# Moving the issue of the experts' down weights from SyncE to ScalarE's DMA queue in a two-layer decoder trunk

### What does this kernel compute?

```python
def expert_block(args):
    xblk, e = args
    h = jax.nn.silu(xblk @ w_gate[e]) * (xblk @ w_up[e])   # (256, 1024) @ (1024, 512), twice
    return h @ w_down[e]                                   # (256, 512) @ (512, 1024)

for i in range(DEPTH):
    h = h + mixer_i(rms_norm(h, g_mix[i]))
    h = h + hier_moe(rms_norm(h, g_ffn[i]), ...)           # all 32 experts
    gate = sigmoid(rms_norm(h, g_ple[i]) @ ple_w_gate[i])
    h = h + gate * (p[i] @ ple_w_proj[i])
```

### What was edited?

SyncE issues only gate and up for all experts from the third on (and down for the first expert of a layer, as before). ScalarE issues down of expert e+2 on its own DMA queue right behind its copy of y of expert e, so behind the same wait on `y_mm`. The last turn of ScalarE's loop, whose two experts have nothing to reload, is written out behind a loop that is one turn shorter. Bytes, buffers and arithmetic are the same.

```diff
@@ SyncE
                 for g in range(2):
                     gate_up_load(L, e, ring[:, s, 4096 * g:4096 * (g + 1)], g, gu_in[s])
-                if used is not None:
-                    sp.wait_ge(y_mm, used)
-                down_load(L, e, ring[:, s, 8192:12288], dn_in[s])
+                if used is None:
+                    down_load(L, e, ring[:, s, 8192:12288], dn_in[s])
...
                     gate_up_load(1, NE - 1, R1[1], 1, gu_in[1])
-                    sp.wait_ge(y_mm, NE + NE - 2)
-                    down_load(1, NE - 1, R1[2], dn_in[1])
@@ ScalarE
-                with act.Fori(0, NE // 2) as it:
-                    for s in range(2):
-                        n = it * 2 + (s + NE * L + 1)
...
+                def expert_steps(it, s, reload):
+                    n = it * 2 + (s + NE * L + 1)
...
+                    act.wait_ge(y_mm, n)
+                    nc.scalar.copy(ysb, PS[:, BY, 0:Q4]).then_inc(y_ok, 1)
+                    if reload:
+                        act.dma_start(ring[:, s, 8192:12288],
+                                      moe_w_down[L, it * 2 + (s + 2)].rearrange("(p k) d -> p (k d)", k=4)).then_inc(dn_in[s], 16)
+
+                with act.Fori(0, NE // 2 - 1) as it:
                     for s in range(2):
...
+                        expert_steps(it, s, True)
+                for s in range(2):
+                    expert_steps(NE // 2 - 1, s, False)
```

More of the change, by code:

```diff
@@ new lines, in expert_steps @@
+                def expert_steps(it, s, reload):
+                    n = it * 2 + (s + NE * L + 1)
+                    gi = it * 2 + (s + g0 + 2)
+                    e = it * 2 + s
+                    act.wait_ge(tab_ok, L + 1)
+                    more = act.value_load(tab[0:1, 0, bass.ds(e, 1)], min_val=0, max_val=7)
+                    before = act.value_load(tab[0:1, 1, bass.ds(e, 1)], min_val=0, max_val=64)
+                    with act.If(more > 0):
+                        with act.Fori(0, more) as r:
+                            c = before + r + 1
+                            act.wait_ge(X["x_ga"], c)
+                            nc.scalar.copy(xg, PS[:, BGX, 0:Q4]).then_inc(X["x_xg"], 1)
+                            act.wait_ge(X["x_gu"], c)
+                            nc.scalar.activation(gs[64:128, :], PS[0:64, BGU, 0:256], ACT.Silu).then_inc(X["x_sil"], 1)
+                            act.wait_ge(X["x_y"], c)
+                            nc.scalar.copy(ysb, PS[:, BY, 0:Q4]).then_inc(X["x_ysb"], 1)
+                    act.wait_ge(gu_mm, n)
+                    nc.scalar.activation(gs[64:128, :], PS[0:64, BGU, 0:256], ACT.Silu).then_inc(sil_ok, 1)
+                    act.wait_ge(ga_mm, gi)
+                    nc.scalar.copy(xg, PS[:, BGX, 0:Q4]).then_inc(xg_ok, 1)
+                    act.wait_ge(y_mm, n)
[3 more added lines that the diff above has]
+                                      moe_w_down[L, it * 2 + (s + 2)].rearrange("(p k) d -> p (k d)", k=4)).then_inc(dn_in[s], 16)
```

### What did one profiled run look like?

How to read it: one execution, slowest core, us unless ns; L and a number is a source line. 1 busy time by engine, 2 the same in 40 slices (tenths; PEclk the granted TensorE clock), 3 DMA queues, 4 the chain that set the end, 5 groups by cost and what they waited for, 6 DMA issues and landing times.

```text
span 1409.9 us, 27825 instructions
## 1 busy us (share of the span) xinstructions
PE 1073.7 (76%) x10440; PEld 605.7 (43%) x10441; DVE 292.5 (21%) x870; ACT 243.3 (17%) x560; POOL 426.0 (30%) x731
## 2 busy tenths in 40 slices
PE   5897978677677766778999789686777577776768
PEld 4663544334343333434455555443334343343433
DVE  3663121000000000003327771200000000000011
ACT  2002221111111111112211671111111111111111
POOL 2100045333434334331000130443443434452520
PEclk9896989889888888888999899898989888888979
DMA  8649649999999999996313602699999999997930
GB/s 273 171 103 359 229 182 414 430 426 430 427 429 429 427 430 428 428 430 238 125 60 142 277 18 117 265 395 427 429 428 428 430 428 429 429 427 331 430 166 30
DMA packets 69243, 454.41 MB, mean 322 GB/s; under 512 B 12090, under 2 KB 28210, under 8 KB 44626
## 3 DMA queue, kind: packets, MB, share of 16 engines
q1 hardware_dynamic: 58146, 447.91, 76.7%
q10 hardware_dynamic: 11056, 5.93, 1.9%
HBM read 451.60 MB, written 2.22 MB: 322 GB/s over the span
## 4 chain that ended last, share of the span: by engine, by line
DMA 47%; PE 40%; DVE 6%; issue 4%; SPq 1%; ACT 1%; ACTq 1%; POOL 0%; DVEq 0%
DMA ring<-in_moe_w_up 42%; PE PS L556 14%; PE PS L447 9%; PE PS L531 2%; PE PS L507 2%; DMA ring<-in_moe_w_down 2%; PE PS L571 2%; DMA glu_rows<-ppw 1%; PE PS L543 1%; PE PS L761 1%; PE PS L734 1%; PE PS L435 1%; PE PS L486 1%; PE PS L578 1%; SPq L318 1%
## 5 line engine op out<-in xcount | busy, mean ns | idle before, releaser
L556 PE MATMUL PS<-ring,arena 128*32 128x256 f32 x4128 | 344.3, 498 | 213.2 <-DMA ring<-in_moe_w_up 187.7
L556 PEld LDWEIGHTS PS<-ring,arena 128*32 128x32 f32 x4128 | 162.8, 138 | 384.1 <-issue 234.0
L1401 DVE TENSOR_TENSOR arena<-PS,arena 64x256 f32<-64x256 f32 x65 | 27.8, 428 | 640.4 <-ACT arena L1160 634.6
L571 PE MATMUL PS<-ring,arena 128*32 128x256 f32 x2080 | 125.7, 381 | 30.8 <-DVE arena L1404 30.8
L974 POOL TENSOR_SCALAR arena<-arena 128x32 f32<-128x32 f32 x64 | 18.9, 295 | 345.6 <-PE PS L543 342.6
L1160 ACT ACTIVATE arena<-PS 64x256 f32<-64x256 f32 x64 | 24.2, 378 | 554.1 <-PE PS L556 554.1
L933 POOL TENSOR_SCALAR arena<-arena 128x512 f32<-128x512 f32 x67 | 105.7, 1578 | 21.5 <-POOL arena L980 12.9
L571 PEld LDWEIGHTS PS<-ring,arena 128*32 128x32 f32 x2080 | 73.0, 109 | 61.1 <-issue 37.4
L927 POOL TENSOR_SCALAR arena<-arena 128x32 f32<-128x32 f32 x260 | 88.7, 364 | 13.1 <-POOL arena L974 12.9
L935 POOL TENSOR_TENSOR arena<-arena 128x512 f32<-128x512 f32 x67 | 85.4, 1274 | 5.6
L543 PE MATMUL PS<-hn,arena 128*32 128x256 f32 x1072 | 75.5, 395 | 10.0 <-DMA ring<-in_moe_w_down 9.3
(11 more groups left out here) (305 smaller groups left out, 1149.8 us busy)
## 6 DMA issues: line engine op xcount, KB each, us to landing
ring<-in_moe_w_up SPq DMA_DIRECT2D x64, 2048.0 KB, 23.1
ring<-in_moe_w_down SPq DMA_DIRECT2D x64, 2048.0 KB, 24.7
ring<-in_moe_w_gate SPq DMA_DIRECT2D x63, 2048.0 KB, 18.7
wb<-in_ple_w_gate SPq DMA_DIRECT2D x4, 2048.0 KB, 24.0
ring<-in_nsa_w_in SPq DMA_DIRECT2D x3, 2048.0 KB, 20.6
ring<-in_conv_w_pw SPq DMA_DIRECT2D x4, 1024.0 KB, 5.8
wb<-in_nsa_w_in SPq DMA_DIRECT2D x2, 2048.0 KB, 14.7
wb<-in_nsa_cmp_w SPq DMA_DIRECT2D x2, 2048.0 KB, 8.4
```

Source lines behind the costliest of these rows:

```text
L556: i = pe.matmul(PS[32 * j:32 * j + 32, BGU, 0:256].rearrange("q (p c) -> q p c", c=2), xT[:, k, :], w[:, k, :].rearrange("q (p h c) -> q h ...
L571: i = pe.matmul(PS[32 * j:32 * j + 32, BY, 0:Q4], hT[:, c, 32 * f:32 * f + 32], w_dn(s)[:, f, c, Q4 * j:Q4 * (j + 1)], start=(q == 0), sto ...
```

### How fast was the old version?

| what | before |
| --- | --- |
| median of 3 runs (lowest to highest) | 1402.18 us (1392.08 to 1407.75) |
| the profiled execution's own time | 1412.1 us |
| span of the profiled execution | 1409.9 us |
| TensorE busy | 1073.7 us (76%) |
| ScalarE busy | 243.3 us (17%) |
| DMA queue q1 (SyncE's): bytes, share of 16 engines | 447.91 MB, 76.7% |
| DMA queue q10 (ScalarE's): bytes, share of 16 engines | 5.93 MB, 1.9% |
| share of the last-ending chain on loads of up weights | 42% |

### Faster or slower?

The edit cost 0.81% of the run time.

| | before | after |
| --- | --- | --- |
| median of 13 executions | 1402.18 us | 1414.27 us |
| ratio after to before, 95% interval | | 1.0081 (1.0054 to 1.0108) |
| span of the profiled execution | 1409.9 us | 1411.4 us |

The change costs 0.81%, about 11.4 us of 1402.18 us; the two medians themselves differ by 12.1 us. So the stretches that the change touches are compared, not the spans.

What follows compares the result with a forecast made beforehand. The prediction took the DMA engines to bound the expert loops. About 4.9 us at layer 0's end, 3 to 5 us at layer 1's and tenths for issue made 8 to 10, taken as 8: 1410 us, 8 times in 10 within 1396 to 1422.

Steps and rivals of the forecast that it cites:

- the engines are the limit: In both layers' expert loops the DMA engines are busy all the time, at 428 GB/s; TensorE is not the limit.
- the stream keeps its rate with two queues: Expert loops: the forecast time counts no rate change from the second queue; a 3% change either way was named separately.
- the clear slowdown: Expert loops: two queues read in turn slow the stream 3%, 22 us more, 1432 us; slower by over 1%: chance 0.28.
- the gain from a faster one: Expert loops: two queues raise the stream's rate 3%, time near 1388 us; faster by over 1%: chance 0.12.
- SyncE's wait for the down product held no load back: Expert loops: TensorE does down of e-2 before gate and up of e-1, so freeing SyncE's wait gains nothing.
- down lands early and that nobody needs it early: Expert loops: in its own queue down shares the engines with gate and up and lands early, without need.
- the last down would land ahead of the last up: End of each layer: the last down lands before the last up, which then lands about 4.9 us later.
- The end of layer 0: Last expert of layer 0: 4.9 us of down transfer, hidden behind gate and up products before, is lost.
- The end of layer 1: Layer 1, expert 30: its gate and up products are put off likewise, costing 3 to 5 us.
- the size of the sum: Whole kernel: both layer ends and ScalarE's issue add 8 to 10 us; 8 was taken.
- ScalarE's issue: ScalarE's own issuing of down costs some tenths of a us, where it waits for TensorE anyway.
- the gap of 3.51 us: Layer 1, before the last expert: this gap may swallow part of the delay, leaving 3 to 5 us.

### Why the time moved as it did, and where the prediction was off

The main cause of the slowdown of 0.81%, or 11.4 us, is the order in which the last weights of each layer land; it accounts for some 7 to 8 us, and the rest of about 4 us comes with the second queue and is only partly located. The expert loops are bound by the DMA engines, at 428 to 429 GB/s with either one or two queues. With one queue, the last down of 2048 KB, 4.9 us of transfer, landed while TensorE was at the gate and up products of the same expert. With a queue of its own it lands ahead, and the last up, on which TensorE waits, comes that much later. Moving nothing but the last downs ahead of the last ups, in the one queue and without ScalarE, made the kernel 0.56% (0.28 to 0.83%) slower, about 7.9 us, and put off the last products of layer 0 by 5.0 us and those of expert 30 in layer 1 by 4.9 us. With the last downs back behind the ups, and the rest left on ScalarE's queue, the slowdown fell from 0.81% to 0.31%, by some 7 us; the last products of layer 0 came after 442.1 us and expert 30's of layer 1 after 437.0 us, as before (442.1 and 436.4 us). In another kernel with the same loads, 0.34% slower than before, layer 0 took 441.7 us, but layer 1 took 441.2 us, with 4.0 us lost ahead of an expert that needs an extra pass.

Point by point:

- That the engines are the limit, and that the stream keeps its rate with two queues: borne out (428 GB/s before, 429 GB/s after). So the clear slowdown that the prediction named, a stream 3% slower, did not come, nor did the gain from a faster one. The Trainium skill, in the page "DMA: Bandwidth & Descriptors", section "Issuing engines are not separate DMA queues", says that transfers started by different engines run on the same 16 DMA engines and that another issuer saves only issue time; the trace agrees, with those two rates.
- That SyncE's wait for the down product held no load back: borne out by the order on TensorE, where down of an expert precedes the next expert's gate and up products; no gain appeared that would have come from freeing it.
- That down lands early and that nobody needs it early: borne out; down landed 14.0 us after its issue instead of 24.7 us, and nothing was gained by it. The Trainium skill, in the page "DMA: Bandwidth & Descriptors", section "Queues, rings and completion order", says that each DMA engine takes a packet from each queue with work in turn; the trace agrees: in 9 us in which a down was moving, ScalarE's queue moved 2.10 MB and SyncE's 1.80 MB.
- That the last down would land ahead of the last up and put it off by one transfer in each layer: borne out. The end of layer 0 was put at 4.9 us; it measured 5.7 us, and 5.0 us with the order alone. The end of layer 1 was put at 3 to 5 us; from the expert with the extra pass to expert 30's products the change lost 3.7 us.
- The step that was off is the size of the sum, 8 us forecast and 11.4 us measured: it put the second queue itself, apart from the order, at nothing but some tenths of a us for ScalarE's issue. With the last downs of each layer put back, two kernels still took 0.31% (0.08 to 0.55%) and 0.34% (0.06 to 0.61%) more than before, 4.4 and 4.8 us. Writing out a turn of ScalarE's loop is not it: alone it gave a ratio of 0.9991 (0.9969 to 1.0013). One place is shown: gate and up products no longer start at even steps of about 14.7 us but at short and long ones in turn, 12.2 and 17.8 us, and the expert of layer 1 that needs the extra pass, reached 377.7 to 378.5 us after the stream's start in three kernels with one queue, was reached after 380.6 us with the change, and after 378.2 and 381.8 us in the two kernels with the last downs put back. So 2.9 us of the change's loss in layer 1 lie ahead of its end. Why the starts alternate, and whether this is the whole rest, stays open.
- That the gap of 3.51 us ahead of the last expert of layer 1 may swallow part of the loss: with the order alone 0.80 us of gap were left, and the last products came 1.6 us later than before; with the change 2.67 us were left. But a kernel with the loads of before had a gap of 2.72 us and came to these products 1.5 us earlier than before, so part of this is scatter. What the gap is made of was not tried.

### What carries over to other kernels?

This stream, bound by the DMA engines, gained nothing from a second queue (428 and 429 GB/s), and the second queue gave up the order of landing, which in the one queue was the order of need. Look at what lands last before the engines run dry: it should be the transfer whose landing can hide behind work that is already possible, here the weight of the second product. The price of a wrong order was here about one transfer of 4.9 us for each time the stream ran dry (5.0 and 4.9 us), so count the ends, not the transfers.

### What did the runs show of the hardware?

Two queues with loads of equal size shared the engines about evenly here, but not from the issue on. In the kernel after, ScalarE issues a down at 515.77 us:

```profile
515.77 0.34 ACTq L1162 DMA_DIRECT2D ring<-in_moe_w_down  x1
```

From 516 to 519 us the engines moved only SyncE's loads (q1). From 519 to 528 us they moved the whole down (q10) beside almost as much for SyncE; the columns are packets, MB and share of 16 engines:

```profile
q1 hardware_dynamic: 89, 1.26, 98.9%
...
q10 hardware_dynamic: 128, 2.10, 54.7%
q1 hardware_dynamic: 126, 1.80, 47.1%
```

So the 14.0 us from issue to landing of a down of 2048 KB are not a rate of 150 GB/s: some 3 us of this one's 13.7 us passed before its first packet.

The gate and up products of a steady stream started at short and long steps in turn, 12.2 and 17.8 us in the rows shown, though every expert reads the same bytes and the mean of 20 steps was 14.7 us with one queue and with two.
